# Weight stream in transfers of 1 MB with rows of 8 KB, twelve ring slots in six pairs, five high-half buffers

## The chip, the cores and the metric

The kernel runs on one Trainium2 chip, on all 8 of its cores at once. Each core runs the same program on its own inputs, and no core waits for another. A time is the device time in microseconds (us) of the slowest of the eight cores.

## What is computed

One layer of a decoder trunk for a prompt of 512 tokens and eight sample rows, all in float32, with D = 2048 and an FFN width of 5632. Cut to what matters:

```
mod = (silu(c) @ w_ada + b_ada).reshape(nb, 6, 1, D)            # w_ada: 2048 x 12288
h   = rms_norm(x, g0) * (1 + mod[:, 1]) + mod[:, 0]
q, k, v, p, gb, gc, hc, gl = split(h @ w_in)                    # w_in: 2048 x 10496
merged = sum_i sigmoid(gate_i) * branch_i                       # pooling, short convolution, dilated attention
x   = x + mod[:, 2] * rms_norm(merged @ w_o, g1)
up  = (rms_norm(x, g2) * (1 + mod[:, 4]) + mod[:, 3]) @ w_up    # w_up: 2048 x 11264
f   = (gelu(conv3(up)[gate half]) * conv3(up)[value half]) @ w_down   # w_down: 5632 x 2048
x   = x + mod[:, 5] * rms_norm(f, g3)
```

Each core takes 64 of the 512 prompt tokens and one sample row. With the tokens that its windows reach back to, that is 97 rows for most products, and every core reads all the weights: 352 MB.

## The kernel before, in words

**The stream.** The weights lie in HBM as 672 chunks in the order in which they are used (`schedule`, `STREAM`, `NCH`). A chunk is a [128, 1024] block of float32, 512 KB, so each of the 128 partitions gets one contiguous row of 4 KB. `lay_out_weights` (L113 to L142) writes them on the host. Kinds of chunks, in order: `ada` (the modulation, 0 to 183 with the `va`, `k` and `kv0` chunks strewn among them), `qa`, `qb`, `p`, `c`, `h`, `b` (184 to 227), `gate` (228 to 323), the three branch projections (324 to 343), one `ada` unit, `wo` (352 to 383), three `ada` units, `up` (408 to 583: 22 units of 8 chunks) and `down` (584 to 671).

**The ring.** SBUF holds `RAW` = 11 slots of 4 KB a partition, `raw0` to `raw10` (L243), each with a semaphore `raw_in` of its own (L325). SyncE (L662 to L673) issues one transfer a chunk into slot n % 11, and waits before chunk n until chunk n - 11 has been used. TensorE adds one to `w_used` after the last matmul of each chunk, in order.

**Two paths.** An `ada` chunk goes from the ring straight into TensorE (L574, L581: two matmuls). Each of the 480 others is split first into a high and a low half: ScalarE copies it, rounded, to one of `HI` = 6 buffers `whi` (L1158), VectorE writes chunk minus high half over the slot itself, as `wlo` (L1477), and TensorE then multiplies three times a tile (L398 to L400: high weights by high and low activations, low weights by high activations), six matmuls a chunk for most kinds. ScalarE waits for the chunk's landing and, from the seventh split on, until the chunk six splits before has been used (L1155 to L1157). VectorE waits for ScalarE, TensorE for VectorE.

**The rest.** All other steps (bias rows, squares and sums, turning, softmax, the short convolutions, gelu) are hung on chunk numbers by `after(n, ...)` and run on their engine ahead of or behind chunk n. In `gate`, each of four heads puts work on every engine (`softmax` L1302 on VectorE, `exp` L1016 on ScalarE, `scores` and `values` on TensorE). In `up`, each unit gives ScalarE and VectorE the taps of a convolution, and GpSimd one small load (`up_sb<-in_st_ffn`, L849), two small stores (L850, L852) and every second unit a product (L843). GpSimd's queue also brings in all other tables; these share the 16 DMA engines with the stream.

**Names that the change touches.** `RAW`, `HI` (L62, L63); the return of `lay_out_weights` (L142); `raw` (L243), over which `wlo` lies (L244); `raw_in` (L325), which TensorE waits for at L574 and ScalarE at L1155; the loop of SyncE (L664 to L668).

Of the kernel before, what the change touches and what calls it, by code (L numbers as in the profile page):

```python
# [23 lines left out]
P = 128  # L24
# [34 lines left out]
COL_B, COL_C, COL_H = COL_P + PW, COL_P + PW + CC, COL_P + PW + 2 * CC  # L59
COL_G = COL_P + PW + 3 * CC  # L60
CW = 1024
RAW = 11  # L62
HI = 6  # L63

ADA_COL = (0, 4, 1, 5, 2, 6, 3, 7, *range(8, 24))
VA_BEFORE = (30, 38, 47, 54, 63, 70, 80, 87)
# [34 lines left out]
NCH = len(STREAM)  # L101
# [11 lines left out]
def lay_out_weights(w_ada, w_in, w_pool_br, w_conv_br, w_attn_br, w_o, w_up, w_down):  # L113

    chunks = np.empty((NCH, P, CW), np.float32)

    def tiles(w, k0, nk, col, width):
        return w[k0 * P:(k0 + nk) * P, col:col + width].reshape(nk, P, width).transpose(1, 0, 2)

    for n, (kind, u, q) in enumerate(STREAM):  # L120
        c = chunks[n].reshape(P, 2, 512)
        if kind == "ada":
            c[:] = tiles(w_ada, 2 * q, 2, ADA_COL[u] * 512, 512)
        elif kind == "kv0":
            c[:, :, 0:256] = tiles(w_in, 2 * q, 2, COL_K, 256)
            c[:, :, 256:512] = tiles(w_in, 2 * q, 2, COL_V, 256)
        elif kind == "k":
            chunks[n].reshape(P, 4, 256)[:] = tiles(w_in, 4 * q, 4, COL_K + (2 + 2 * u) * P, 256)
        elif kind == "va":
            c[:] = tiles(w_in, 2 * q, 2, COL_V + 256, 512)  # L130
        elif kind == "qb":
            chunks[n].reshape(P, 4, 256)[:] = tiles(w_in, 4 * q, 4, 512, 256)
        elif kind in ("qa", "p", "c", "h", "b"):
            c[:] = tiles(w_in, 2 * q, 2, {"qa": 0, "p": COL_P, "c": COL_C, "h": COL_H, "b": COL_B}[kind], 512)
        elif kind == "gate":
            c[:] = tiles(w_in, 2 * q, 2, COL_G + u * 512, 512)
        elif kind == "up":
            c[:] = tiles(w_up, 2 * q, 2, u % 2 * DFF + u // 2 * 512, 512)
        else:
            w = {"bra": w_pool_br, "brb": w_conv_br, "brc": w_attn_br, "wo": w_o, "down": w_down}[kind]  # L140
            c[:] = tiles(w, 2 * q, 2, u * 512, 512)
    return chunks  # L142


def constants():
# [77 lines left out]
def layer(nc, a, out):  # L223
    at = {"top": -(-nc.sbuf_base // 32) * 32}

    def place(name, shape, dt=F32, off=None):
        size = -(-int(np.prod(shape[1:])) * (2 if dt == BF16 else 4) // 32) * 32
        o = at["top"] if off is None else off
        if off is None:
            at["top"] += size  # L230
        return nc.alloc_sbuf_tensor_at(name, shape, dt, offset=o).ap()
# [8 lines left out]


    ring0 = at["top"]
    raw = [place(f"raw{i}", [P, CW]) for i in range(RAW)]  # L243
    wlo = [place(f"wlo{i}", [P, CW], F32R, off=ring0 + i * CW * 4) for i in range(RAW)]  # L244
    whi = [place(f"whi{i}", [P, CW], F32R) for i in range(HI)]

# [75 lines left out]

    sem = nc.alloc_semaphore
    named = lambda *names: [sem(n) for n in names]
    raw_in = [sem(f"raw_in{i}") for i in range(RAW)]  # L325
    w_hi, w_lo, w_used = named("w_hi", "w_lo", "w_used")
    act_step, dve_step, pool_step = named("act_step", "dve_step", "pool_step")
    c_in, xm_in, b_in, k_in, km_in, gain_in, vs_in, ks_in, bias_in, xn_in, gain3_in, ffn_in = named(
# [52 lines left out]
    def tensor_program(pe):  # L381
# [5 lines left out]
        def claim(bank, name):  # L387
            n = bank.use(name)
            if n:
                pe.wait_ge(bank.free, n)  # L390
# [176 lines left out]
        for n, (kind, u, q) in enumerate(STREAM):  # L567
# [2 lines left out]
            part = lambda w, i, width: w[:, i * width:(i + 1) * width]  # L570
            if kind == "ada":

                pe.wait_ge(raw_in[n % RAW], 16 * (n // RAW + 1))
                if n == 0:  # L574
                    pe.wait_ge(c_set, 1)
                if q == 0:
                    claim(MOD[u % 2], f"ada{u}")
                for i in range(2):
                    k = 2 * q + i
                    group = slice(k % 4 * ML, (k % 4 + 1) * ML)  # L580
                    t = pe.matmul(MOD[u % 2].ap[group, :], cZ[:, k, :], part(raw[n % RAW], i, 512), start=k < 4, stop=k >= KD - 4,  # L581
                                  tile_position=(0, k % 4 * ML))
                t.then_inc(w_used, 1)
                continue
            m = SPLITS_BY[n]
            pe.wait_ge(w_lo, m + 1)
            hi, lo = whi[m % HI], wlo[n % RAW]
            if kind == "k":
# [73 lines left out]

    def sync_program(sp):
        sp.dma_start(cT, a["cT"]).then_inc(c_in, 16)  # L664
        for n in range(NCH):
            if n >= RAW:
                sp.wait_ge(w_used, n - RAW + 1)
            sp.dma_start(raw[n % RAW], a["weights"][n]).then_inc(raw_in[n % RAW], 16)  # L668

        for j in range(4):  # L670
            sp.wait_ge(y_done, j + 1)
            cols = slice(j * 512, (j + 1) * 512)
            sp.dma_start(out["y"][:, cols], mg[OWN0:TOK, cols]).then_inc(y_st, 16)  # L673
        sp.wait_ge(y_st, 16 * 4)
# [186 lines left out]
    def scalar_program(act):  # L861
# [290 lines left out]
        for n in range(NCH):  # L1152
            if STREAM[n][0] != "ada":
                m = SPLITS_BY[n]
                act.wait_ge(raw_in[n % RAW], 16 * (n // RAW + 1))  # L1155
                if m >= HI:
                    act.wait_ge(w_used, SPLIT[m - HI] + 1)  # L1157
                act.copy(whi[m % HI], raw[n % RAW]).then_inc(w_hi, 1)  # L1158
            for fn, args in steps.get(n, ()):
                fn(*args)  # L1160
# [7 lines left out]
    def vector_program(dve):  # L1168
# [304 lines left out]
        for n in range(NCH):  # L1473
            if STREAM[n][0] != "ada":
                m = SPLITS_BY[n]
                dve.wait_ge(w_hi, m + 1)
                dve.tensor_tensor(wlo[n % RAW], raw[n % RAW], whi[m % HI], ALU.subtract).then_inc(w_lo, 1)  # L1477
            for fn, args in steps.get(n, ()):
# [12 lines left out]
    with nc.Block() as block:  # L1491
        block.tensor(tensor_program)
        block.sync(sync_program)
        block.gpsimd(pool_program)
        block.scalar(scalar_program)
        block.vector(vector_program)
# [56 lines left out]
```

## Time and profile before

| | us |
|---|---|
| median of the 2 runs | 1173.29 |
| the two runs | 1162.59, 1183.99 |
| the profiled execution, its own time | 1159.46 |
| its span on the slowest core (core 3), first to last instruction | 1157.6 |
| spans of its other cores | 1142.7 to 1156.5 |

| of the span of core 3 | |
|---|---|
| TensorE (PE) busy | 1034.6 us, 89% |
| VectorE (DVE) busy | 741.8 us, 64% |
| ScalarE (ACT) busy | 634.1 us, 55% |
| DMA | 366.73 MB, mean 317 GB/s |

Every row below is of the one profiled execution, on its slowest core unless another is named. A matmul's end is modelled in the profile: matmuls follow each other every 0.23 us in the full-speed stages though each is written as 0.39 us long, so TensorE's busy share says more than its work. The DMA share is the mean busy share of the 16 DMA engines; in a stretch it can pass 1.00 a little, since a packet counts where it starts.

### The profile page before, as it was taken

The numbers are of one execution on the slowest core, as the hardware profiler recorded it, in microseconds if no ns is written. First come the engines' busy times: TensorE is split into PE (matmuls) and PEld (weight loads), VectorE is DVE, ScalarE is ACT, GpSimd is POOL, SyncE is SP. The second block draws the span as 40 slices with busy tenths as digits, with TensorE's granted clock in tenths as the row PEclk, the third lists the DMA queues.
The fourth block names the chain that finished last, engine by engine and source line by source line (L and its number), as shares of the span: only waits on it lengthen the run. The fifth ranks groups of instructions, "written<-read, shape, count | busy, mean of one in ns | idle before, by whom it ended". The sixth has DMA issues, their size and how long they took to land.

```text
span 1157.6 us, 12897 instructions; the slowest of 8 cores (1142.7 to 1157.6 us)
## 1 busy us (share of the span) xinstructions
PE 1034.6 (89%) x4654; PEld 626.6 (54%) x4654; DVE 741.8 (64%) x849; ACT 634.1 (55%) x785; POOL 153.1 (13%) x203
## 2 busy tenths in 40 slices
PE   3979988999897899999998897889998999999997
PEld 0225544455455576767765551556665666666554
DVE  0232342211245688868768863779999999898787
ACT  0422111211254677867764762677777777786765
POOL 3000030000004026000103102012111111110000
PEclk9988888999999999989998999999999999999999
DMA  8989999999999999879899999999999999999995
GB/s 279 315 262 330 323 312 334 298 340 333 324 344 279 322 301 323 312 263 327 279 323 332 334 325 335 333 324 330 335 324 329 334 332 327 333 333 328 337 334 186
DMA packets 103457, 366.73 MB, mean 317 GB/s; under 512 B 14923, under 2 KB 14939, under 8 KB 102456
## 3 DMA queue, kind: packets, MB, share of 16 engines
q1 hardware_dynamic: 97232, 352.91, 91.2%
q0 software_dynamic: 6160, 13.00, 4.3%
q8 instruction: 37, 0.61, 0.2%
q14 instruction: 26, 0.21, 0.1%
q10 hardware_dynamic: 2, 0.01, 0.0%
HBM read 364.62 MB, written 1.24 MB: 316 GB/s over the span
## 4 chain that ended last, share of the span: by engine, by line
PE 47%; DMA 32%; DVE 12%; ACT 4%; issue 2%; POOL 1%; SPq 1%; DVEq 0%; ACTq 0%
DMA raw<-in_weights 32%; PE Y L398 9%; PE Y L400 9%; PE Y L399 9%; DVE wlo L1477 8%; ACT whi L1158 3%; PE M L581 2%; PE S L581 2%; DVE t L1419 2%; PE S L502 1%; PE Y L409 1%; PE B L440 1%; DVE xW L1245 1%; PE S L398 1%; PE Y L597 1%
## 5 line engine op out<-in xcount | busy, mean ns | idle before, releaser
L1477 DVE TENSOR_TENSOR wlo<-raw,whi 128x1024 fp32r<-128x1024 f32 x480 | 587.9, 1257 | 233.5 <-ACT whi L1158 220.6
L1158 ACT CAST whi<-raw 128x1024 fp32r<-128x1024 f32 x480 | 499.1, 1050 | 309.5 <-DMA raw<-in_weights 253.7
L398 PE MATMUL Y<-whi,hMh 128*97 128x512 f32 x672 | 274.4, 408 | 41.4 <-DVE wlo L1477 41.1
L400 PE MATMUL Y<-wlo,hMh 128*97 128x512 f32 x672 | 267.2, 398 | 0.0
L399 PE MATMUL Y<-whi,hMl 128*97 128x512 f32 x672 | 266.7, 397 | 0.0
L398 PEld LDWEIGHTS Y<-whi,hMh 128*97 128x97 f32 x672 | 110.3, 164 | 109.9 <-DVE wlo L1477 67.3
L400 PEld LDWEIGHTS Y<-wlo,hMh 128*97 128x97 f32 x672 | 110.3, 164 | 47.3
L399 PEld LDWEIGHTS Y<-whi,hMl 128*97 128x97 f32 x672 | 110.6, 165 | 41.0 <-issue 0.5
L581 PE MATMUL M<-raw,cZ 128*32 128x512 f32 x384 | 71.7, 637 | 23.4 <-DMA raw<-in_weights 23.2
L581 PE MATMUL S<-raw,cZ 128*32 128x512 f32 x384 | 76.5, 632 | 12.4 <-DMA raw<-in_weights 12.3
L581 PEld LDWEIGHTS M<-raw,cZ 128*32 128x32 f32 x384 | 12.9, 111 | 64.3 <-DMA raw<-in_weights 40.5
L692 POOL DMA_DIRECT2D mod_sum<-in_b_ada x24 | 11.9, 496 | 250.9 <-PE B L440 142.1
L581 PEld LDWEIGHTS S<-raw,cZ 128*32 128x32 f32 x384 | 13.2, 111 | 55.6 <-DMA raw<-in_weights 32.7
L398 PE MATMUL Y<-whi,hWh 128*128 128x512 f32 x64 | 29.1, 455 | 14.6 <-DVE wlo L1477 14.6
L398 PE MATMUL Y<-whi,fH 128*97 128x512 f32 x88 | 35.8, 407 | 3.6 <-DVE wlo L1477 3.5
L400 PE MATMUL Y<-wlo,fH 128*97 128x512 f32 x88 | 34.7, 394 | 0.0
L399 PE MATMUL Y<-whi,fL 128*97 128x512 f32 x88 | 34.6, 393 | 0.0
L903 ACT COPY mod_sum<-S 98x512 f32<-98x512 f32 x12 | 7.0, 583 | 50.1 <-PE M L581 27.2
L1199 DVE TENSOR_TENSOR sqW<-sqW 128x1024 f32<-128x1024 f32 x4 | 4.9, 1224 | 45.9 <-ACT sqW L888 45.9
L1419 DVE SCALAR_TENSOR_TENSOR t<-S,ffn_w,t 128x95 f32<-128x95 f32 x136 | 33.5, 308 | 0.6
L903 ACT COPY mod_sum<-M 98x512 f32<-98x512 f32 x12 | 7.0, 580 | 46.7 <-PE S L581 27.2
L849 POOL DMA_DIRECT2D up_sb<-in_st_ffn x22 | 11.6, 528 | 137.0 <-ACTq L1076 137.0
(344 smaller groups left out, 1194.2 us busy)
## 6 DMA issues: line engine op xcount, KB each, us to landing
raw<-in_weights SPq DMA_DIRECT2D x672, 512.0 KB, 11.6
xW<-in_xW POOLq DMA_DIRECT2D x4, 1024.0 KB, 23.4
gate<-in_norm_g POOLq DMA_DIRECT2D x2, 776.0 KB, 13.0
bias<-d_bias POOLq DMA_DIRECT2D x4, 384.0 KB, 13.8
xM<-in_xM POOLq DMA_DIRECT2D x1, 776.0 KB, 13.4
scale<-in_norm_g POOLq DMA_DIRECT2D x1, 776.0 KB, 11.3
x<-in_xN POOLq DMA_DIRECT2D x1, 776.0 KB, 10.1
out_y<-mg SPq DMA_DIRECT2D x4, 128.0 KB, 2.3
```

What stands on the lines that cost most here:

```text
L398: pe.matmul(dst, xh, hi, start=first, stop=False, skip_group_check=True)
L399: pe.matmul(dst, xl, hi, start=False, stop=False, skip_group_check=True)
L400: return pe.matmul(dst, xh, lo, start=False, stop=last, skip_group_check=True)
L409: signal(bank, f"bias{g}", pe.matmul(bank.ap[0:HG, 0:n1 - n0], relb[:, g * HG:(g + 1) * HG], onehot[:, g, n0:n1], start=True, stop=True))
L440: t = pe.matmul(B.ap[0:NR, :], sel_rows, rows, start=True, stop=True)
L581: t = pe.matmul(MOD[u % 2].ap[group, :], cZ[:, k, :], part(raw[n % RAW], i, 512), start=k < 4, stop=k >= KD - 4, tile_position=(0, k % 4 * ...
L692: gp.dma_start(mod_sum[u % 2][MB:MB + 1, :], a["b_ada"][:, ADA_COL[u] * 512:(ADA_COL[u] + 1) * 512]).then_inc(mod_bias[u % 2], 16)
L849: gp.dma_start(up_sb[u % 3][SMP - 2:SMP, :], a["st_ffn"][:, cols]).then_inc(st_f[u % 3], 16)
L903: act.copy(mod_sum[u % 2][0:MB, :], MOD[u % 2].ap[0:MB, :]).then_inc(mod_row, 1)
L1158: act.copy(whi[m % HI], raw[n % RAW]).then_inc(w_hi, 1)
L1419: step(dve.scalar_tensor_tensor(out=t[:, c, 2:NR], in0=src[:, c, 2 - d:NR - d], scalar=ffn_w[:, i, w:w + 1], in1=t[:, c, 2:NR], op0=ALU.mu ...
L1477: dve.tensor_tensor(wlo[n % RAW], raw[n % RAW], whi[m % HI], ALU.subtract).then_inc(w_lo, 1)
```

## The change

The host lays the chunks out in pairs: of chunks 2m and 2m + 1, partition p's two rows stand side by side, so each partition has one contiguous row of 8 KB and a pair is 1 MB. SyncE issues 336 transfers, one a pair. The ring has 12 slots in 6 pairs (48 KB a partition in place of 44 KB), with one semaphore a pair. A pair is asked for again when the later of its two chunks has been used. Both chunks wait for the whole pair's landing. To make room, ScalarE's high-half buffers go from 6 to 5.

```diff
-RAW = 11
-HI = 6
+RAW = 12
+HI = 5
@@ lay_out_weights
-    return chunks
+    return chunks.reshape(NCH // 2, 2, P, CW).transpose(0, 2, 1, 3)
@@ layer
-    raw = [place(f"raw{i}", [P, CW]) for i in range(RAW)]
+    raw2 = [place(f"raw2_{i}", [P, 2, CW]) for i in range(RAW // 2)]
+    raw = [raw2[i // 2][:, i % 2, :] for i in range(RAW)]
@@
-    raw_in = [sem(f"raw_in{i}") for i in range(RAW)]
+    raw_in = [sem(f"raw_in{i}") for i in range(RAW // 2)]
@@ tensor_program
-                pe.wait_ge(raw_in[n % RAW], 16 * (n // RAW + 1))
+                pe.wait_ge(raw_in[n % RAW // 2], 16 * (n // RAW + 1))
@@ sync_program
-        for n in range(NCH):
-            if n >= RAW:
-                sp.wait_ge(w_used, n - RAW + 1)
-            sp.dma_start(raw[n % RAW], a["weights"][n]).then_inc(raw_in[n % RAW], 16)
+        for m in range(NCH // 2):
+            slot = m % (RAW // 2)
+            if 2 * m >= RAW:
+                sp.wait_ge(w_used, 2 * m - RAW + 2)
+            sp.dma_start(raw2[slot], a["weights"][m]).then_inc(raw_in[slot], 16)
@@ scalar_program
-                act.wait_ge(raw_in[n % RAW], 16 * (n // RAW + 1))
+                act.wait_ge(raw_in[n % RAW // 2], 16 * (n // RAW + 1))
                 if m >= HI:
                     act.wait_ge(w_used, SPLIT[m - HI] + 1)
                 act.copy(whi[m % HI], raw[n % RAW]).then_inc(w_hi, 1)
```

## Rows read from the trace of the kernel before

**Rows 1.** The page: 40 slices of the span, DMA packets, queues, chain.
```profile
DMA  8989999999999999879899999999999999999995
...
DMA packets 103457, 366.73 MB, mean 317 GB/s; under 512 B 14923, under 2 KB 14939, under 8 KB 102456
...
q1 hardware_dynamic: 97232, 352.91, 91.2%
...
DMA raw<-in_weights 32%; PE Y L398 9%; PE Y L400 9%; PE Y L399 9%; DVE wlo L1477 8%; ACT whi L1158 3%; PE M L581 2%; PE S L581 2%; DVE t L1419 2%; PE S L502 1%; PE Y L409 1%; PE B L440 1%; DVE xW L1245 1%; PE S L398 1%; PE Y L597 1%
...
raw<-in_weights SPq DMA_DIRECT2D x672, 512.0 KB, 11.6
xW<-in_xW POOLq DMA_DIRECT2D x4, 1024.0 KB, 23.4
```

**Rows 2.** Busy time by stretch, core 3; last columns: granted clock, DMA share, GB/s.
```profile
0.00:60.00 60.00, 39.88 (x108) 9.47 (x108) 9.83 (x19) 15.91 (x18) 9.90 (x22) 1.00 0.91 293
...
480.00:540.00 60.00, 60.00 (x283) 42.04 (x282) 45.57 (x43) 40.48 (x45) 0.00 (x0) 0.94 0.82 281
540.00:600.00 60.00, 58.41 (x271) 39.97 (x270) 42.99 (x41) 39.79 (x44) 4.24 (x9) 1.00 0.95 309
...
840.00:900.00 60.00, 54.37 (x239) 36.49 (x238) 54.77 (x79) 46.28 (x66) 10.76 (x15) 1.00 0.99 325
...
960.00:1020.00 60.00, 53.71 (x238) 35.84 (x237) 54.56 (x79) 46.91 (x64) 13.27 (x17) 1.00 0.99 331
...
1130.00:1157.60 27.60, 20.14 (x86) 13.54 (x84) 19.46 (x20) 13.63 (x15) 0.00 (x0) 0.94 0.48 181
```

**Rows 3.** The same for shorter stretches of core 3: start, late stage, end.
```profile
15.00:30.00 15.00, 6.04 (x14) 0.56 (x12) 0.00 (x0) 0.00 (x0) 0.00 (x0) 1.00 1.00 346
40.00:50.00 10.00, 10.00 (x19) 1.35 (x17) 1.92 (x2) 4.40 (x8) 0.51 (x1) 1.00 1.01 347
1090.00:1110.00 20.00, 18.53 (x76) 11.75 (x75) 15.45 (x14) 14.95 (x15) 0.00 (x0) 1.00 0.98 331
...
1135.00:1140.00 5.00, 5.00 (x24) 3.49 (x23) 4.80 (x5) 4.22 (x4) 0.00 (x0) 1.00 1.02 412
```

**Rows 4.** The last of these stretches on core 2.
```profile
1135.00:1140.00 5.00, 4.08 (x18) 2.57 (x16) 2.11 (x4) 1.42 (x3) 0.00 (x0) 1.00 0.00 0
```

**Rows 5.** Chain that ended last, its first 70 us: start us, us, what.
```profile
5.19 26.00 DMA raw<-in_weights
31.23 1.92 PE M L581 x4
33.15 3.50 PE Y L409 x4
...
67.36 15.34 DMA raw<-in_weights
```

**Rows 6.** The page: the two halves of a split.
```profile
L1477 DVE TENSOR_TENSOR wlo<-raw,whi 128x1024 fp32r<-128x1024 f32 x480 | 587.9, 1257 | 233.5 <-ACT whi L1158 220.6
L1158 ACT CAST whi<-raw 128x1024 fp32r<-128x1024 f32 x480 | 499.1, 1050 | 309.5 <-DMA raw<-in_weights 253.7
```

**Rows 7.** Timeline, last matmuls of TensorE: start us, us, engine, line, form.
```profile
1148.54 0.39 PE L399 MATMUL B<-whi,fL 128*97 128x512 f32 x1
1148.77 0.40 PE L400 MATMUL B<-wlo,fH 128*97 128x512 f32 x1
1149.00 0.39 PE L398 MATMUL B<-whi,fH 128*97 128x512 f32 x1
```

**Rows 8.** Waits between 480 and 570 us: us in total, times, longest.
```profile
ACT whi L1158 <- PE Y L400: 25.9, 27, 7.0
DVE wlo L1477 <- ACT whi L1158: 11.0, 19, 3.4
DVE sc L1310 <- PE S L504: 7.5, 2, 4.2
```

**Rows 9.** Timeline of VectorE, one head's softmax step.
```profile
462.35 1.48 DVE L1310 SCALAR_TENSOR_TENSOR sc<-S,bias 97x1280 f32<-97x1280 f32 x1
464.17 1.49 DVE L1314 TENSOR_REDUCE stats<-sc 97x1 f32<-97x1280 f32 x1 [0.34 <-DVE sc L1310]
465.69 0.15 DVE L1316 TENSOR_SCALAR stats<-stats 97x1 f32<-97x1 f32 x1
```

**Rows 10.** Waits between 780 and 1130 us.
```profile
POOL out_ffn_s L852 <- DMA up_sb<-in_st_ffn: 102.1, 20, 5.9
POOL up_sb L849 <- ACTq L1076: 86.5, 19, 8.0
ACT whi L1158 <- DMA raw<-in_weights: 73.8, 138, 1.9
...
ACT whi L1158 <- PE Y L400: 3.4, 8, 0.9
```

**Rows 11.** DMA issues: KB each, median us from issue to landing.
```profile
up_sb<-in_st_ffn POOLq DMA_DIRECT2D x22, 4.0 KB, 5.8
```

## The prediction

> **What bounds the kernel now.** I read the page's slices and DMA part first, then the windows by stretch, then the chain, then the waits. The slices show the DMA engines at nine tenths or more in most of the span, with thin places at the very start, just before the middle and at the end; the landing of weights is also the largest single part of the chain, 32% [rows 1]. The windows say it in numbers: from 600 to 1130 us the DMA share is 0.98 to 1.00 and the rate 325 to 335 GB/s, of which two stretches are shown, and only three places lie clearly below: 0 to 60 us (0.91), 480 to 600 us (0.82, then 0.95) and the last 27.6 us (0.48) [rows 2]. The bytes of the whole run at 331 GB/s are 366.73 / 0.331 = 1108 us [rows 1, 2]. So the kernel is a stream of weights at the rate that memory gives, plus some 50 us of thin places.
>
> Why is the rate 331? Not because of the row size or the number of transfers. When core 2 has no transfer left, core 3 moves 412 GB/s between 1135 and 1140 us, with the same 4 KB rows and 512 KB transfers [rows 3, 4]. At 412 / 16 = 25.75 GB/s an engine needs 159 ns for a row, everything that a row and a transfer cost included; at 331 it needs 198 ns. The 39 ns between are lost in something that the cores share. In all of this the queue is deep: a chunk takes 11.6 us from issue to landing while one lands every 0.524 / 0.331 = 1.58 us, so 7.3 of the 11 slots are on their way and 3.7 are in the hands of ScalarE, VectorE and TensorE, which is a hold of 5.8 us a slot [rows 1, 2].
>
> **The change part by part.** The sum stands against the profiled execution: span 1157.6 us, own time 1159.5 us. The median of the two runs shown, 1173.3 us, lies 1.2% higher, and the lower of them 3.1 us higher.
>
> *Rows of 8 KB, half the transfers.* The trace has one place where long rows carry much of the traffic: between 15 and 30 us the 1 MB loads of xW (four of them, still landing then) run beside the stream, and the rate is 346 GB/s; between 40 and 50 us, when those have landed, it is 347 with rows of 4 KB alone [rows 1, 3]. (xW's rows are 8 KB on both sides. The page counts 1001 packets of 8 KB or more, which is more than all other long rows make without xW's 512, so such a row does travel as one packet [rows 1].) The row size therefore gave nothing there, and I take a gain of 0. The ends: if long rows held the stream at the 347 GB/s of the start through the 950 us outside the thin places, that is 950 x (1 - 331/347) = 44 us gained; if they cost what the stretches of like work differ by among themselves, 325 against 331, it is 950 x (331/325 - 1) = 18 us lost [rows 2, 3]. What a transfer costs beyond its rows hides in the 7.3-deep queue; SyncE issues 336 instructions less, and nothing waits for SyncE's issuing.
>
> The Trainium skill ("DMA: Bandwidth & Descriptors", section "Anatomy of one DMA") prices a transfer at about 2.0 us fixed plus its bytes, and advises 1 MiB or more at a time. Taken one by one, 336 transfers fewer would be worth 336 x 2.0 = 672 us. That is a rule for a transfer that is waited for; here seven are under way at once, and I count nothing.
>
> *The ring.* A pair comes back when its later chunk is used, and its earlier chunk waits for the later one's landing: hold 5.8 + 1.6 = 7.4 us. Twelve slots at 1.58 us a chunk are a round of 19.0 us, so 11.6 us are left on the way, 3.7 pairs: as deep as before. In the saturated stages this costs nothing; what hides it is that queue, and it would have to lose 10 us to matter.
>
> *The start.* TensorE's chain begins at 31.2 us with a chunk that has just landed, and runs for 36 us, in which the ring fills and the DMA engines fall idle for 0.09 x 60 = 5.4 us [rows 2, 5]. With pairs that chunk comes with its later neighbour. Seven chunks have landed in the 26 us of the chain's first row, 3.7 us each: at worst +3.7 us for the chain. On the other side one slot more fills before the engines fall idle: -1.6 us. Longer packets of the stream also take a larger part beside xW, which brings the pair in sooner. Between -1.6 and +3.7; I take +1.
>
> *The end.* The last two chunks land together. ScalarE needs 1.05 us and VectorE 1.26 us for each, TensorE six matmuls at 0.23 us, 1.4 us [rows 6, 7]. If TensorE has nothing queued then, the pair costs 1.4 us more than one chunk; if it is still behind, nothing. I take +1, between 0 and +1.4.
>
> *Five high-half buffers.* In the FFN stage ScalarE waited for TensorE only 3.4 us in 350 us [rows 10], because it waits for landings there; five buffers instead of six shift nothing that sets the time. In the gate stage (480 to 570 us) it is the other way: ScalarE waited 25.9 us for a buffer, 27 times, and TensorE was busy throughout [rows 2, 8]. There the low half of chunk m can be ready 1.05 + 1.26 = 2.3 us after chunk m - 6 was used, and TensorE reaches it after five more chunks, 6.9 us [rows 6, 7]: a lead of 4.6 us. With five buffers it is 5.5 - 2.3 = 3.2 us. A head's softmax step keeps VectorE from splitting for 3.5 us (462.35 to 465.84 us) [rows 9], 0.3 us more than the new lead, so four heads cost 4 x 0.3 = 1 us. Its wait for the scores (up to 4.2 us [rows 8]) falls while TensorE does the head's own matmuls. The other end: each head costs the whole lost lead, 4 x 1.4 = 5.6 us; or the head's own matmuls cover it, 0. I take +1. The cover here is TensorE's own work; without it, up to 5.6 us.
>
> *Sum.* 0 + 0 + 1 + 1 - 1 (the twelfth slot once more in the thin place at 480 to 540 us, where the ring empties and fills; 0 to -1.6) + 1 = +2 us: 1161.5 us in the manner of the profiled execution. The plain run nearest to it was 3 us above its own time, so I forecast 1164 us. What is late next in every stage is what is late now: the landing of weights.
>
> **The rivals.**
>
> *A, memory gives more to long rows.* The loss of 39 ns a row arises where cores share memory, and what it depends on the trace does not say; the rate was 347 at the start and 331 later with the same rows [rows 3], so it is no fixed ceiling. If a run of 8 KB brings the stream to the early rate, the gain is the 44 us above; VectorE at 54.56 of 60 us [rows 2] would go from 91% to 95% and not stop it: 1164 - 44 = 1120 us. Half of that already passes 2% (23 us). For it: half as many changes of place in memory. Against it: 346 beside 347.
> The Trainium skill ("HBM Reference", section "Specifications") puts a core's share at about 358 GB/s when both cores of a pair stream. The trace stays at 331 and only passes it when a neighbour has finished (412). At 358 the gain would be 950 x (1 - 331/358) = 72 us, an estimate from that page.
>
> *B, long packets hold up GpSimd's small loads, and it ends slower.* In each unit of `up` GpSimd waits for a load of 4 KB that lands in 5.8 us though it is two rows [rows 10, 11]: it stands behind the stream's packets. If it stood behind as many packets of twice the length, it would take 11.6 us. GpSimd's slack a unit is its wait for ScalarE, 86.5 / 19 = 4.6 us [rows 10]. The point from which it decides is 5.8 + 4.6 = 10.4 us; beyond it each of the 22 units pays in full: 22 x 1.2 = 26 us, 1190 us. Against it: that the delay goes by packets and not by bytes is not seen, and the doubling must be nearly whole.
>
> *C, the lost buffer and the pairs bite in the gate stage.* Its 5.6 us with the start's 3.7 and the end's 1.4 give 1159.5 + 3.1 + 10.7 = 1173 us, within 2%; only if the branch and merge stage behind it suffers alike could it reach 2%.
>
> *D, the row is cut.* The packets stay at 4 KB and their number above 90,000: only the ring changes, 1164 us.
>
> **How the numbers follow.** Forecast 0.55; A (by more than 2%) 0.20; B 0.07; C 0.13, of which 0.03 beyond 2%; D 0.05. Faster by over 2% is A: 0.20. Slower by over 2% is B and the end of C: 0.10. Within 2%, about what a measurement of this kernel can tell from no change, is the rest: 0.70. The forecast's own range is 1164 - 15 to 1164 + 18 (the loss bound of the rate). The range that should hold the time 8 in 10 reaches into A to three quarters of its gain, 1130 us, and up to just short of B, 1188 us.
>
> **What would show each step.** Long rows: some 43,000 packets fewer in the stream's queue, and 325 to 337 GB/s at share 1.00 in the stretches from 600 to 1130 us; 340 or more there is A. Ring: landing of 1 MB in 11 to 12.5 us, DMA share 0.98 or more in those stretches. Start: the chain's first landing ends between 30 and 35 us. High halves: ScalarE's wait for TensorE grows in the gate stage, and TensorE shows a few waits for VectorE near the heads. B: the small load lands in over 10 us and ScalarE or TensorE waits for GpSimd. Wrong altogether would be a DMA share below 0.95 in the FFN stages, since then pairs starve the queue, which none of these sums has.

## The result and the profile after

The changed kernel takes 1142.83 us (median of 11 runs); the kernel before, measured beside it, 1158.98 us. The ratio is 0.9875, 95% interval [0.9843, 0.9907]: 1.25% faster, 14.5 us of 1159. The profiled execution took 1141.34 us against 1159.46, 18.1 us less. That is less than the 2% that the text above calls a move, yet it is clear of noise. The forecast was +2 us, 1164 us: the sign is wrong. The time lies inside the wide range (1130 to 1188 us) and below the forecast's own (1149 to 1182 us). In some executions the cores ran at a lowered clock and took longer: a ratio here leaves these out, a median does not.

The page of the changed kernel, with the lines that answer [rows 1]:

```profile
span 1139.6 us, 12562 instructions; the slowest of 8 cores (1127.4 to 1139.6 us)
...
DMA  9989999999999999899799999999999999999994
...
DMA packets 55071, 366.69 MB, mean 322 GB/s; under 512 B 9547, under 2 KB 9563, under 8 KB 11064
...
q1 hardware_dynamic: 48848, 352.88, 92.0%
...
raw<-in_weights SPq DMA_DIRECT2D x336, 1024.0 KB, 11.4
xW<-in_xW POOLq DMA_DIRECT2D x4, 1024.0 KB, 31.7
```

The row of 8 KB does travel as one packet: the stream's queue has 48,848 packets in place of 97,232. A pair lands in 11.4 us, where a single chunk took 11.6. Windows of its slowest core, core 7, answering [rows 2] (last columns: granted clock, DMA share, GB/s):

```profile
0.00:60.00 60.00, 37.40 (x117) 10.44 (x118) 9.92 (x19) 15.92 (x18) 9.90 (x22) 1.00 0.92 297
480.00:540.00 60.00, 60.00 (x275) 40.62 (x273) 46.78 (x43) 42.25 (x45) 0.00 (x0) 0.99 0.93 296
540.00:600.00 60.00, 57.52 (x254) 40.44 (x254) 41.73 (x40) 39.44 (x44) 4.25 (x9) 0.92 0.90 297
780.00:1080.00 300.00, 281.76 (x1229) 189.68 (x1228) 274.24 (x364) 232.47 (x312) 48.60 (x65) 1.00 1.00 337
```

The same last stretch of the kernel before:

```profile
780.00:1080.00 300.00, 277.16 (x1210) 186.01 (x1209) 274.66 (x369) 232.11 (x310) 52.28 (x69) 1.00 0.99 331
```

The places below a full DMA share are still there (0.92, 0.93 and 0.90 in the windows above). What moved most is the rate where the DMA engines are full: 331 to 337 GB/s. 352.3 MB are 1064 us at the one rate and 1045 at the other, so if all of it went at these rates, this alone would be worth some 19 us. The experiments ask which part of the change did it (longer rows, fewer transfers, or the ring) and what the pairs cost.

### The profile page after: what moved, and what is told of

Its sections match the earlier page's. It is cut to its first block, busy times and chain, and to the rows that moved or that the text cites. A ratio compares the mean times of both kernels' runs of the same rounds, so it can differ in the third digit from the quotient of the medians.

```text
span 1139.6 us, 12562 instructions; the slowest of 8 cores (1127.4 to 1139.6 us)
## 1 busy us (share of the span) xinstructions
PE 1019.6 (89%) x4654; PEld 627.2 (55%) x4654; DVE 737.1 (65%) x849; ACT 623.8 (55%) x785; POOL 153.1 (13%) x203
## 2 busy tenths in 40 slices
DMA packets 55071, 366.69 MB, mean 322 GB/s; under 512 B 9547, under 2 KB 9563, under 8 KB 11064
## 3 DMA queue, kind: packets, MB, share of 16 engines
q1 hardware_dynamic: 48848, 352.88, 92.0%
## 4 chain that ended last, share of the span: by engine, by line
PE 48%; DMA 27%; DVE 16%; ACT 5%; issue 3%; POOL 1%; DVEq 0%; SPq 0%; ACTq 0%
DMA raw<-in_weights 27%; DVE wlo L1479 12%; PE Y L399 10%; PE Y L401 9%; PE Y L400 9%; ACT whi L1160 3%; DVE t L1421 3%; PE M L582 2%; PE S L582 2%; ACT t L1092 1%; PE Y L410 1%; PE S L503 1%; PE B L441 1%; PE B L523 1%; PE S L399 1%
## 5 line engine op out<-in xcount | busy, mean ns | idle before, releaser
L1160 ACT CAST whi<-raw 128x1024 fp32r<-128x1024 f32 x480 | 488.6, 1049 | 302.2 <-DMA raw<-in_weights 246.0
L582 PE MATMUL M<-raw,cZ 128*32 128x512 f32 x384 | 65.7, 675 | 26.9 <-DMA raw<-in_weights 26.9
L582 PE MATMUL S<-raw,cZ 128*32 128x512 f32 x384 | 66.9, 660 | 20.9 <-DMA raw<-in_weights 20.8
L582 PEld LDWEIGHTS S<-raw,cZ 128*32 128x32 f32 x384 | 11.6, 113 | 56.2 <-DMA raw<-in_weights 33.2
L851 POOL DMA_DIRECT2D up_sb<-in_st_ffn x22 | 11.6, 527 | 127.1 <-ACTq L1078 127.1
## 6 DMA issues: line engine op xcount, KB each, us to landing
raw<-in_weights SPq DMA_DIRECT2D x336, 1024.0 KB, 11.4
xW<-in_xW POOLq DMA_DIRECT2D x4, 1024.0 KB, 31.7
```

The lines of the kernel that those rows point to most:

```text
L851: gp.dma_start(up_sb[u % 3][SMP - 2:SMP, :], a["st_ffn"][:, cols]).then_inc(st_f[u % 3], 16)
```

## The experiments

Each ratio is to the kernel before, timed on the same chip beside it. The runs are spread over several chips, on which the kernel before took between 1158 and 1170 us, so kernels of different chips are compared by their ratios.

### Rows, transfers and ring taken apart

**rows4k_1mb**: pairs and ring as changed, but two rows of 4 KB a partition.

```diff
-    return chunks.reshape(NCH // 2, 2, P, CW).transpose(0, 2, 1, 3)
+    return chunks.reshape(NCH // 2, 2, P, CW)
-            sp.dma_start(raw2[slot], a["weights"][m]).then_inc(raw_in[slot], 16)
+            sp.dma_start(raw2[slot], a["weights"][m].rearrange("i p c -> p i c")).then_inc(raw_in[slot], 16)
```

> Pairs, ring and buffers as in the changed kernel, one transfer of 1 MB a pair, but each partition's data come as two separate rows of 4 KB. Row theory (a row of 8 KB in memory is what raised the rate): the packets of the stream are 4 KB again, the rate in the FFN stages falls back from about 338 to about 331 GB/s, and the time is that of the kernel before, ratio 0.997 to 1.003. Transfer theory (half as many transfers is what raised it): rate about 338, ratio 0.985 to 0.991.

Measured: 1164.82 us, ratio 1.0077 [1.0061, 1.0093].

**ring_alone**: the kernel before with `RAW = 12`, `HI = 5`.

> The kernel before with 12 slots and 5 high-half buffers, still 672 transfers of 512 KB with rows of 4 KB. Row theory and transfer theory: rate about 331 GB/s in the FFN stages, ratio 0.997 to 1.003 (one slot more and one buffer less, each under 2 us). Ring theory (the twelfth slot is what gained): ratio below 0.992.

Measured: 1154.61 us, ratio 0.9977 [0.9955, 1.0000].

**rows2k_1mb**: as rows4k_1mb, but four rows of 2 KB a partition and pair.

> The changed kernel with rows of 2 KB in memory, four a partition and pair, still one transfer of 1 MB a pair. Row theory, if the gain of a doubled row carries on downwards: rate in the FFN stages under 325 GB/s and ratio 1.01 to 1.04. Transfer theory: no change of rate with the row, 338 GB/s and ratio 0.985 to 0.991.

Measured: 1215.10 us, ratio 1.0503 [1.0479, 1.0527].

The windows of 780 to 1080 us of these three, in this order:

```profile
780.00:1080.00 300.00, 277.10 (x1211) 186.11 (x1210) 273.50 (x369) 228.88 (x315) 53.25 (x71) 1.00 1.00 331
```

```profile
780.00:1080.00 300.00, 277.62 (x1210) 186.32 (x1211) 273.47 (x362) 232.27 (x309) 50.71 (x68) 1.00 1.00 330
```

```profile
780.00:1080.00 300.00, 266.82 (x1165) 177.68 (x1164) 262.95 (x358) 223.46 (x308) 54.02 (x76) 1.00 1.00 316
```

The DMA engines are full in all of them, and the rate goes by the row: 316, 331 and 337 GB/s for rows of 2, 4 and 8 KB. 672 transfers or 336 make no difference at rows of 4 KB (330 and 331). The transfer theory falls, and so does the ring theory: ring_alone's interval reaches to 1.0000. At share 1.00 a row holds its engine for 16 x bytes / rate: 103.7 ns, 198.0 ns and 388.9 ns. Two short rows against one long: 207.4 - 198.0 = 9.4 ns, and 396.0 - 388.9 = 7.1 ns. The times say the same: from rows of 4 KB to 8 KB at equal transfers, (1.0077 - 0.9875) x 1159 = 23.4 us for 43,008 rows fewer, 2688 an engine, is 8.7 ns a row; from 2 to 4 KB, 49.4 us for 5376, 9.2 ns. The intervals of the ratios leave the 23.4 us open by about 4 us and the 49.4 by about 3. A fixed price a row of 7 to 9 ns fits both steps.

It also shows what the pairs cost. Against ring_alone, with the same buffers, rows and rate, rows4k_1mb takes (1.0077 - 0.9977) x 1159 = 11.6 us more, give or take 3. So the change is -2.7 us (slot and buffer, hardly clear of noise), +11.6 (pairs), -23.4 (rows): -14.5 us.

**rows8k_512k**: rows of 8 KB in two transfers of 64 partitions each; the waits for a pair count both.

```diff
+            for half in range(2):
+                rows = slice(64 * half, 64 * half + 64)
+                sp.dma_start(raw2[slot][rows], a["weights"][m][rows]).then_inc(raw_in[slot], 16)
```

> The changed kernel with each pair fetched by two transfers of 512 KB, one for partitions 0 to 63 and one for 64 to 127, rows of 8 KB: the number of transfers of the kernel before with the rows of the changed one. Row theory: rate about 338 GB/s, ratio 0.985 to 0.991. Transfer theory: about 331 GB/s, ratio 0.997 to 1.003.

Measured: 1500.93 us (six runs from 1450.52 to 1529.91), ratio 1.2620 [1.2547, 1.2692]. Both theories miss by far, so the run does not separate them: it brought in a cost of its own. From 780 to 1080 us on its slowest core:

```profile
780.00:1080.00 300.00, 199.20 (x799) 107.74 (x800) 160.27 (x181) 124.79 (x163) 31.03 (x33) 0.89 1.02 233
```

The engines are busy throughout (share 1.02) and move 233 GB/s; on the other seven cores it is 234 to 316, at the same share. So a packet of the same 8 KB takes longer when the transfer covers half of the partitions, and by an amount that differs from core to core. Why was not tried.

### The row's price by itself

Three kernels leave out all the computation and keep the weight stream, over a ring of 12 slots; the outputs are filled with zeros.

```diff
+        for m in range(NCH // N):
+            slot = m % SLOTS
+            if m >= SLOTS:
+                sp.wait_ge(landed[slot], 16 * (m // SLOTS))
+            sp.dma_start(ring[slot], a["weights"][m]).then_inc(landed[slot], 16)
```

**stream_4k**, with N = 1:

> Leaves out everything but the weight stream: 672 transfers of 512 KB with rows of 4 KB into a ring of 12 slots, each slot asked for again as soon as it has landed; the outputs are filled with zeros. Fixed cost per row theory (every row holds its DMA engine 8 to 9 ns beyond its bytes, also while the cores share memory): 331 to 336 GB/s, 352.3 MB in 1050 to 1065 us, times up to 1080 us. Theory that the difference of 4 KB and 8 KB arises only beside compute: the same time as with rows of 8 KB within 3 us.

Measured: 1081.06 us (4 runs from 1080.79 to 1082.21).

**stream_8k**, with N = 2:

> The same stream alone with 336 transfers of 1 MB and rows of 8 KB. Fixed cost per row: 43,008 rows fewer than with 4 KB, 2688 an engine, at 8 to 9 ns, so 21 to 24 us less than with rows of 4 KB, 338 to 343 GB/s. Compute theory: no difference.

Measured: 1060.53 us (1059.88 to 1060.93).

**stream_16k**, with N = 4:

> The same stream alone with 168 transfers of 2 MB and rows of 16 KB, three slots of four chunks. Fixed cost per row: half the gain of the step before, 11 to 12 us less than with rows of 8 KB. If the cost is instead tied to something at 8 KB, or a longer row is cut into packets of 8 KB: no difference.

Measured: 1055.37 us (1053.10 to 1060.12).

From 100 to 1000 us of the three (VectorE and GpSimd busy, clock, DMA share, GB/s):

```profile
100.00:1000.00 900.00, 0.00 (x0) 0.00 (x0) 1.00 1.00 334
```

```profile
100.00:1000.00 900.00, 0.00 (x0) 0.00 (x0) 1.00 1.00 341
```

```profile
100.00:1000.00 900.00, 0.00 (x0) 0.00 (x0) 1.00 1.00 343
```

No compute is needed for the difference: 20.5 us from 4 to 8 KB, 7.6 ns for each of the 2688 rows less an engine. The amount on the way is the same in all three (a slot lands 18.4 to 18.7 us after it was asked for), so it is not the depth. The step to 16 KB gave 5.2 us, 3.8 ns a row, about half of what was expected of a fixed price, and one of its four runs (1060.12 us) gained hardly anything: the price is not quite fixed, and most of what rows can give is had at 8 KB.

Does the price arise where cores share memory? The ends of the runs can tell. Cores 0 and 1, 2 and 3 and so on form pairs, and a core runs faster once the other of its pair has no transfer left [rows 3, 4]. Such stretches of ring_alone (core 0, rows of 4 KB), of the changed kernel (core 4) and of changed_again, below (core 5, both rows of 8 KB):

```profile
1123.00:1130.00 7.00, 6.75 (x30) 4.47 (x29) 6.50 (x6) 5.67 (x7) 0.00 (x0) 1.00 1.02 412
```

```profile
1113.00:1118.00 5.00, 4.22 (x19) 2.70 (x18) 4.61 (x4) 4.05 (x5) 0.00 (x0) 1.00 1.00 418
```

```profile
1129.00:1134.00 5.00, 4.85 (x22) 3.13 (x21) 4.11 (x4) 4.06 (x5) 0.00 (x0) 1.00 1.01 424
```

Taking every 1 us in which the other core's DMA share is under 0.1 and the core's own at least 0.9, and dividing the rate by the share, gives 405 GB/s in each of the three kernels with rows of 4 KB (50 stretches) and 413 to 420 in five with rows of 8 KB there (62 stretches). That is 161.7 ns for a short row and 312 to 317 ns for a long one, so two short rows take 6 to 11 ns more than one long. This estimate is rough, but the price is there with the neighbour gone, and of the same size. It speaks against a cost of sharing; which part of a core's own path asks for it is not shown.

The kernel before is within 7% of its bare stream (stream_4k, ratio 0.9349), so the other 93% are out of reach of anything but bytes and rate.

### How coarse and how deep the ring may be

**ffn_rows16k**: transfers of 2 MB with rows of 16 KB for `up` and `down`. The host lays out groups of one, two or four chunks, SyncE takes a group's size from a list.

```diff
+for _k, _upto in ((2, 408), (4, 672)):
+    ...
+        for n, k in GROUPS:
+            if n + k > RAW:
+                sp.wait_ge(w_used, n + k - RAW)
```

> The changed kernel with transfers of 2 MB and rows of 16 KB for chunks 408 to 671 (up and down), pairs before. Fixed cost per row: 264 x 128 / 4 rows less than pairs have (16,896 pair rows become 8,448), 528 an engine at 8.5 ns, so 4.5 us less: ratio to the kernel before 0.9875 - 0.004 = 0.984. Against it stands the coarser ring: three groups of four; if a group is held 10.5 us of a round of 18.6 us the DMA share in 780 to 1080 us stays 0.99 and the gain shows; if the ring runs dry there, the share falls below 0.97 and the time is above the changed kernel's.

Measured: 1167.43 us, ratio 1.0078 [1.0045, 1.0110]. The ring runs dry (share 0.92), as the second half of the expectation had it:

```profile
780.00:1080.00 300.00, 273.25 (x1197) 183.88 (x1196) 270.33 (x366) 223.49 (x313) 52.77 (x71) 1.00 0.92 324
```

**five_pairs_hi6**: `RAW = 10`, `HI = 6` in the changed kernel.

> The changed kernel with 10 slots in 5 pairs and 6 high-half buffers, rows of 8 KB. Queue theory (what is left on the way, 11.6 us, is enough and to spare): a round of 15.5 us less a hold of 7.4 leaves 8 us on the way; DMA share in 780 to 1080 us 0.98 or more, rate 335 or more, ratio 0.987 to 0.995. Rival (the sixth pair is what lets pairs work): share under 0.97 and ratio above 1.00.

Measured: 1193.50 us, ratio 1.0178 [1.0141, 1.0215], 3.0% above the changed kernel on that chip.

```profile
780.00:1080.00 300.00, 277.18 (x1217) 186.74 (x1216) 276.24 (x376) 233.18 (x321) 55.36 (x76) 1.00 1.00 330
```

Neither expectation holds as a whole. The share stays at 1.00 here, and most of the time is lost ahead of this stretch: the first `gate` unit ends at 462.7 us (mean of the 8 cores) against 441.7 in changed_again, below. There the queue does run dry: in the three stretches of 60 us from 180 to 360 us the DMA share is 0.83, 0.92 and 0.95 against 0.91, 0.99 and 1.00 (means of the 8 cores). From 180 to 240 us on the slowest core, five_pairs_hi6, then changed_again:

```profile
180.00:240.00 60.00, 50.97 (x225) 27.66 (x226) 12.94 (x16) 10.34 (x14) 2.54 (x7) 0.83 0.77 281
```

```profile
180.00:240.00 60.00, 53.34 (x249) 30.15 (x248) 9.95 (x10) 7.46 (x10) 1.46 (x3) 0.86 0.92 291
```

So a full DMA share in one stage does not prove that the ring is deep enough for the others, and the sixth pair is no luxury. The rate above, 330 where changed_again has 336 (331 and 335 as means of the 8 cores), is not explained: hi4, below, has six pairs and 333 as its mean.

### What pairs and buffers cost in the gate stage

ScalarE's sigmoid step runs once when each of the 12 `gate` units is complete. From its first start to its last, the stage can be read on every core. The line for the slowest core (start of the first and last in us), for the kernel before, ring_alone, rows4k_1mb and the changed kernel:

```profile
L1014 ACT ACTIVATE sg<-Y x12: 583/598/601, 444.6 to 601.5; 97x512 f32<-97x512 f32 x12
```

```profile
L1014 ACT ACTIVATE sg<-Y x12: 584/596/600, 437.8 to 598.5; 97x512 f32<-97x512 f32 x12
```

```profile
L1016 ACT ACTIVATE sg<-Y x12: 583/595/599, 449.6 to 609.4; 97x512 f32<-97x512 f32 x12
```

```profile
L1016 ACT ACTIVATE sg<-Y x12: 586/595/601, 436.3 to 593.6; 97x512 f32<-97x512 f32 x12
```

Single lines scatter by several us, so I compare means over the 8 cores: 154.3, 154.3, 157.0 and 156.4 us. Going from six high-half buffers to five (with a slot more) cost nothing here that these means show. Pairs cost 2.1 to 2.7 us.

The same lines show where most of the pairs' 11.6 us lie: ahead of this stage. The first start is at 435.6 us in ring_alone and at 446.1 in rows4k_1mb (means of the 8 cores), 10.5 us later, where the mean spans differ by 11.4 (1146.4 and 1157.8 us). From 60 to 120 and from 180 to 240 us, ring_alone (core 6), then rows4k_1mb (core 0):

```profile
60.00:120.00 60.00, 50.84 (x260) 25.54 (x259) 20.16 (x32) 12.09 (x19) 3.04 (x6) 0.89 0.98 323
180.00:240.00 60.00, 54.69 (x293) 29.62 (x292) 11.87 (x12) 9.10 (x12) 1.94 (x4) 0.97 0.97 324
```

```profile
60.00:120.00 60.00, 44.72 (x244) 22.10 (x243) 18.86 (x30) 11.66 (x19) 2.55 (x5) 0.80 0.91 292
180.00:240.00 60.00, 53.12 (x260) 30.55 (x261) 11.18 (x11) 10.00 (x13) 1.46 (x3) 0.91 0.89 302
```

As means of the 8 cores the DMA share there is 0.97 and 0.96 with single chunks, 0.93 and 0.92 with pairs: the ring of pairs runs dry more often in the thin places. By the bytes moved, rows4k_1mb is 8 us behind at 240 us and 10.5 at 480 us.

**gate_singles**: chunks 228 to 343 as single transfers with rows of 4 KB.

```diff
+for _k, _upto in ((2, 228), (1, 344), (2, 672)):
```

> The changed kernel, but chunks 228 to 343 (gates and branch projections) come as single transfers of 512 KB with rows of 4 KB; pairs of 8 KB rows everywhere else. If the pairs' landing and release is what makes the gate stage longer (169 us for chunks 228 to 324 in the changed kernel and 171 with pairs of 4 KB rows, against 166 with single chunks and the same 12 slots and 5 buffers), that stage falls to 165 to 167 us and the whole by 3 to 4 us, ratio to the kernel before 0.983 to 0.986. If something else does it, such as the placement of the buffers, it stays at 169 or more and the ratio at 0.9875.

**hi4**: `HI = 4` in the changed kernel.

> The changed kernel with 4 high-half buffers in place of 5. Prediction's sum for a lost buffer (lead of TensorE's next chunk falls by 1.4 us, from 3.2 to 1.8, and a head's softmax step of 3.5 us then shows with 1.7 us): 4 x 1.7 = 7 us in the gate stage, ratio 0.991 to 0.995. Rival (buffers do not set the time there): within 2 us of the changed kernel, ratio 0.986 to 0.989.

**changed_again**:

> The changed kernel itself, on the same chip as the three others and timed beside them: ratio 0.984 to 0.991, chunks 228 to 324 in 168 to 171 us.

Measured, in this order: 1155.01, 1164.14 and 1157.04 us, ratios 0.9896 [0.9867, 0.9926], 0.9928 [0.9905, 0.9951], 0.9881 [0.9862, 0.9900]. The same lines of the three:

```profile
L1026 ACT ACTIVATE sg<-Y x12: 582/596/597, 443.8 to 599.2; 97x512 f32<-97x512 f32 x12
```

```profile
L1016 ACT ACTIVATE sg<-Y x12: 587/592/599, 439.7 to 602.5; 97x512 f32<-97x512 f32 x12
```

```profile
L1016 ACT ACTIVATE sg<-Y x12: 586/593/598, 448.5 to 604.7; 97x512 f32<-97x512 f32 x12
```

Means over the cores: 153.7, 162.1 and 156.9 us (the 165 to 171 us of the expectations run from chunk 228 to 324, other marks than these). With single chunks the stage is 3.2 us shorter, as expected, but the whole does not become the 3 to 4 us faster (0.9896 and 0.9881, their intervals overlap). The shorter rows may take it back: 7,424 rows more are 464 an engine, some 4 us at 8.5 ns, an estimate. The fifth buffer, in contrast, carries weight: without it the stage is 5.2 us longer and the whole 0.0047 x 1169.81 = 5.5 us.

### The start

The chain's first landing and TensorE's first step behind it, in ring_alone, rows4k_1mb and the changed kernel (before: [rows 5]):

```profile
4.38 25.03 DMA raw<-in_weights
29.45 1.92 PE M L581 x4
```

```profile
2.69 29.74 DMA raw<-in_weights
32.48 1.92 PE M L582 x4
```

```profile
2.60 25.76 DMA raw<-in_weights
28.41 1.92 PE M L582 x4
```

Pairs of 4 KB rows put the start of TensorE's chain off by 3.0 us. With rows of 8 KB it is 4.1 us earlier again, while the loads of xW, already in rows of 8 KB, land in 31.7 us in place of 23.4 [rows 1] (23.7 in rows4k_1mb, 20.4 in rows2k_1mb): the longer the stream's rows, the larger its part of the same engines.

## Why the prediction was right or wrong

**The rate: wrong, and the step is in the sum.** The prediction put the gain of long rows at 0; it was 23.4 us with equal transfers. It was mis-sized for two reasons. The first is the argument on the bound: 412 GB/s against 331 with the same rows laid the loss to what the cores share and acquitted the row [rows 3, 4]. That does not follow. By the ends of the runs a part of 6 to 11 ns is in the row's time at 412 GB/s (161.7 ns; the 159 of the prediction left out that the share was 1.02), and by the stream kernels 7.6 ns of it is paid at 334 GB/s as well; waiting for memory does not hide it. The second is the comparison of 346 with 347 GB/s at the start [rows 3]: those stretches differ in more than the row. The changed kernel, all in rows of 8 KB, has 348 GB/s from 15 to 30 us and 323 from 40 to 50, so the early rate does not tell of the row. The value 0 came from a range of -44 to +18 us; the range held the 23.4, the value did not.

**The time in the range: partly luck.** Two terms were off in opposite directions, the rows by 23.4 us and the pairs by some 10, and the one hid part of the other. Had the pairs cost what the sum gave them, the gain would have been some 24 us, just beyond 2%.

**Rival A** had the direction, and half of its size: 337 GB/s, not 347. Its mechanism does not fit: the gain is no return to an early rate and no share of memory won back, but a price a row that is also there with the neighbour gone.

**Transfers: right.** 672 or 336 at equal rows: 330 and 331 GB/s, with seven chunks or more under way. The Trainium skill ("DMA: Bandwidth & Descriptors", section "Anatomy of one DMA") gives 2.0 us fixed a transfer, for transfers that GpSimd issues; of a gain of that kind nothing showed in this stream, which SyncE issues.

**The ring: right for the FFN stages, wrong to call it ample.** Landing 11.4 us (predicted 11 to 12.5), share 1.00 in the FFN stages. But the sum knew only saturated stages, and "it would have to lose 10 us to matter" falls: with five pairs, 3 us less on the way, the time rose by 3%, and 21 of the 31 us by which the mean spans differ were lost ahead of the gate stage.

**Pairs: sized too small.** Start and end together were +2 us, and the gate stage was charged for the buffer alone. Pairs cost 11.6 us. 10.5 us are there when the gate stage begins, of which 3.0 are the start's delay, near the worst case of +3.7; the sum had nothing for the other 7.5, most of them lost before 240 us, where pairs leave the ring dry more often. 2.7 more are the gate stage. The end's +1.4 us does not show: behind the gate stage pairs were, if anything, 2 us faster. The share of the stream beside xW was forecast, and took the start's part back: in the changed kernel the first landing ended at 28.4 us, ahead of the 30 to 35 given.

**Five buffers: near.** +1 us (0 to 5.6) against 0 in the gate stage. ScalarE's wait for TensorE there hardly grew from its 25.9 us [rows 8]:

```profile
ACT whi L1160 <- PE Y L401: 26.4, 31, 6.3
```

The sum by leads holds one buffer further on: 7 us forecast for four, 5.5 measured.

**Rival B: wrong.** The small load of `up` lands in 6.1 us after 5.8 [rows 11], not in 11.6: its wait does not double with the packet.

```profile
up_sb<-in_st_ffn POOLq DMA_DIRECT2D x22, 4.0 KB, 6.1
```

**Rival C** was half right: pairs bite, but mostly ahead of the gate stage, and the whole did not become slower. **Rival D** was wrong (55,071 packets in all).

## What to carry to other kernels

When the DMA engines are full, count rows: here each contiguous run cost its engine some 8 ns beyond its bytes, 2% of the time between 4 and 8 KB and 4% between 2 and 4, and little beyond 8. Get long rows from the layout on the host, and pay for coarser transfers with depth: with ten slots, or in groups of four, the ring ate more than the rows gave. Judge that depth in the stages where the DMA share is below 1.00, since there it is lost first. To price a change of row, vary the row alone in the same stage; a rate from another stage of the kernel is no substitute.

## What the runs showed of the hardware

Transfers over 64 of the 128 partitions ran at 233 to 316 GB/s, by core, with the engines fully busy, against 337 or 338 over all of them. At DMA share 1.00 and rows of 8 KB the rate was not one number either: 331 to 338 as means of the 8 cores of different kernels. A row cost 6 to 11 ns beyond its bytes also while the other core of the pair was idle. And the whole weight stream with nothing beside it, on all cores, goes at 334 GB/s with rows of 4 KB and 341 with 8 KB; the Trainium skill ("HBM Reference", section "Specifications") puts a core's share at about 358, and no long stretch of a run here came to it.
